# Pool stage of a two-block transformer kernel: group matrices on the weighted residual, and the norm's root and the shift put on at the eviction

**Profile.** The page is one execution under the profiler, slowest core; times in us unless marked ns, Lnnn a source line. Parts: engine busy times, 40 slices in busy tenths (PEclk is TensorE's granted clock), DMA queues, the critical chain, the costliest instruction groups (busy, mean ns, idle before and its releaser), DMA issues.

```text
span 2641.2 us, 27017 instructions
## 1 busy us (share of the span) xinstructions
PE 2517.8 (95%) x10690; PEld 1923.6 (73%) x10690; DVE 1698.4 (64%) x2154; ACT 966.5 (37%) x1274; POOL 103.3 (4%) x186
## 2 busy tenths in 40 slices
PE   7998869999998999999999999999999999999997
PEld 4884338788887788887774578888877646788886
DVE  7886587865656855668985585555699755733334
ACT  4324334422424422333654342222346543422221
POOL 0111000000000000000000000000000000000000
PEclk9998779999999999999999899999999999999998
DMA  7461002455552454553221025554522210223222
GB/s 281 153 232 40 16 16 104 133 178 188 181 171 88 138 180 168 176 167 112 89 81 46 25 96 167 170 182 153 178 103 83 68 36 33 84 97 98 96 91 77
DMA packets 66423, 315.36 MB, mean 119 GB/s; under 512 B 7127, under 2 KB 12631, under 8 KB 45304
## 3 DMA queue, kind: packets, MB, share of 16 engines
q1 hardware_dynamic: 41240, 222.39, 24.4%
q0 software_dynamic: 25056, 91.24, 10.6%
HBM read 311.50 MB, written 2.10 MB: 119 GB/s over the span
## 4 chain that ended last, share of the span: by engine, by line
PE 84%; DVE 11%; ACT 1%; issue 1%; DMA 1%; SPq 0%; DVEq 0%; ACTq 0%
PE psum L556 24%; PE psum L557 23%; PE psum L558 23%; PE psum L875 2%; DVE rstd L1354 1%; DVE squares L1402 1%; PE psum L894 1%; DVE x_lo L1397 1%; PE psum L689 1%; PE psum L904 1%; PE psum L748 1%; PE psum L893 1%; DVE w_lo L1503 1%; DMA big<-in_ada_first 1%; PE psum L926 1%
## 5 line engine op out<-in xcount | busy, mean ns | idle before, releaser
L556 PE MATMUL psum<-x_hi,w_hi 128*128 128x512 f32 x1968 | 782.8, 398 | 15.8 <-DVE squares L1452 10.7
L557 PE MATMUL psum<-x_lo,w_hi 128*128 128x512 f32 x1968 | 768.0, 390 | 0.0
L558 PE MATMUL psum<-x_hi,w_lo 128*128 128x512 f32 x1968 | 767.9, 390 | 0.0
L1503 DVE TENSOR_TENSOR w_lo<-w_raw,w_hi 128x2048 fp32r<-128x2048 f32 (+1 forms) x192 | 418.8, 2181 | 340.4 <-ACT w_hi L1026 338.0
L1026 ACT ACTIVATE w_hi<-w_raw 128x2048 fp32r<-128x2048 f32 (+1 forms) x192 | 350.5, 1826 | 527.2 <-DMA w_raw<-in_w 526.9
L556 PEld LDWEIGHTS psum<-x_hi,w_hi 128*128 128x128 f32 x1968 | 370.9, 188 | 109.8 <-issue 22.5
L557 PEld LDWEIGHTS psum<-x_lo,w_hi 128*128 128x128 f32 x1968 | 370.9, 188 | 78.7 <-issue 5.3
L558 PEld LDWEIGHTS psum<-x_hi,w_lo 128*128 128x128 f32 x1968 | 370.5, 188 | 78.4
L556 PE MATMUL psum<-hidden_hi,w_hi 128*128 128x512 f32 x912 | 356.4, 391 | 0.0
L558 PE MATMUL psum<-hidden_hi,w_lo 128*128 128x512 f32 x912 | 354.9, 389 | 0.0
L557 PE MATMUL psum<-hidden_lo,w_hi 128*128 128x512 f32 x912 | 354.8, 389 | 0.0
(11 more groups left out here) (387 smaller groups left out, 2565.5 us busy)
## 6 DMA issues: line engine op xcount, KB each, us to landing
w_raw<-in_w SPq DMA_DIRECT2D x160, 1024.0 KB, 4.9
ada_w<-in_ada POOLq DMA_DIRECT2D x164, 512.0 KB, 4.0
w_raw<-in_w SPq DMA_DIRECT2D x32, 704.0 KB, 4.1
big<-in_ada_first SPq DMA_DIRECT2D x12, 768.0 KB, 14.2
big<-in_ada POOLq DMA_DIRECT2D x10, 512.0 KB, 5.7
extra<-in_w_uq SPq DMA_DIRECT2D x8, 384.0 KB, 3.1
residual<-in_xT SPq DMA_DIRECT2D x2, 1024.0 KB, 9.6
cond_row<-in_c_row SPq DMA_DIRECT2D x4, 512.0 KB, 5.7
```

The lines of the kernel that those rows point to most:

```text
L556: mm(o, w_h, x_h, start=first, stop=False)
L557: mm(o, w_h, x_l, start=False, stop=False)
L558: return mm(o, w_l, x_h, start=False, stop=last)
L1503: v.tensor_tensor(wl[:, r, 0:n], raw[:, r, 0:n], wh[:, r, 0:n].bitcast(f32), ALU.subtract).then_inc(w_split.sem, 1)
```

**Timings so far.**

| what | value |
|---|---|
| time, median of 3 | 2642.93 us (2642.85 to 2646.84) |
| the profiled execution: its time, its span | 2643.06 us, 2641.2 us |
| TensorE busy in matmuls | 2517.8 us, 95% of the span |
| VectorE busy | 1698.4 us, 64% |
| ScalarE busy | 966.5 us, 37% |
| chain that ended last, by engine | TensorE 84%, VectorE 11%, ScalarE 1%, issue 1%, DMA 1% |
| where the pool lies in the span | about 810 to 856 us |

**Reference program.**

```python
h = h + gate_mlp * mlp(...)                                # end of the layer before
a = rmsnorm(h, norm1_g) * (1 + scale) + shift              # one root per token
for g, win in enumerate((2, 4, 8, 16)):                    # four groups of 256 channels
    mean = window_mean(a[..., group g], win)               # over tokens, clipped at both ends
    dlt[g] = mean - a[..., group g]
y[g] = dlt[g] @ pool_w[g]                                  # 256 x 256
h = h + gate * (y * pool_scale)
h = h + gate2 * mlp(rmsnorm(h, norm2_g) * (1 + scale2) + shift2)
```

**Change tried.** The residual times the norm's weight, without the root, is written by ScalarE to a tile of its own beside the squares, during the last product before the pool. The group matrices are applied to that. The sum of squares is brought to one number per token and partition by five small matmuls (the tokens of a block are the partitions there), the root is taken on a tile of 128 x 5, and inverted there. The shift passes through the group matrices as a row: VectorE sums the weight rows times the shift during the last product before, two matmuls with ones spread the sum over the partitions, and ScalarE copies it to SBUF. VectorE takes the result of the group matrices out of PSUM, times the root plus that row. The banks of PSUM and the moment at which the group matrices are loaded are changed accordingly.

```diff
@@ -193,6 +193,9 @@
         xz_at = cursor[0]
         xz = place("x_mod", [P, KD, T])
         xl = place("x_lo", [P, KD, T], f32r, at=xz_at)
+        pool_x = place("pool_x", [P, KD, T], at=first_at)
+        pool_w = place("pool_w", [P, 4, T], at=xz_at + 4 * 4 * T)
+        pool_acc = place("pool_acc", [P, 2, T], at=xz_at)
 
         raw_at = cursor[0]
         raw = place("w_raw", [P, RING, SLOT])
@@ -377,7 +380,9 @@
         pool_band = small[:, 0:5, :].rearrange("p a t -> p (a t)")[:, 0:len(POOL) * POOL_N * POOL_COLS]
         pool_band = pool_band.rearrange("p (g i n) -> p g i n", g=len(POOL), i=POOL_N)
         pool_z = big[:, 16:26, :].rearrange("p a t -> p (a t)").rearrange("p (i n) -> p i n", i=POOL_N)
-        pool_banks = ((0, 1, 2), (3, 4, 7))
+        pool_banks = ((1, 3, 4), (0, 2, 7))
+        pool_shift = big[:, 26:28, :].rearrange("p a t -> p (a t)")
+        pool_roots = cols[:, 16:16 + POOL_N]
         block = ctx.enter_context(nc.Block())
 
 
@@ -459,11 +464,13 @@
             eng.wait_ge(S("angles2").sem, 1)
             load(small[:, 0:5, :].rearrange("p a t -> p (a t)")[:, 0:len(POOL) * POOL_N * POOL_COLS], a["pool_band"], "pool_loaded")
             load_stage(mlp1[2])
-            load_stage(mlp1[3])
+            for s in range(4):
+                load_slot(mlp1[3], s)
+            load(pool_w[:], a["pool_w"].rearrange("p (a n) -> p a n", a=4), "pool_w_loaded")
+            load_stage(mlp1[3], 4)
             load_slot(mlp2[0], 0)
             load_slot(mlp2[0], 1)
             eng.wait_ge(slot_done.sem, stages[9].slot0)
-            load(big[:, 12:16, :], a["pool_w"].rearrange("p (a n) -> p a n", a=4), "pool_loaded")
             eng.wait_ge(ada_read.sem, LATE_N + MODS_N)
             load(cond_row[:], a["c2_row"], "row_loaded")
             for st in mlp2:
@@ -807,27 +814,37 @@
             products(mixed[4], xh, xl)
             mlp(mlp1)
 
-            row_sums()
-            eng.wait_ge(L("pool_loaded").sem, L("pool_loaded").next(me, 2))
+            eng.wait_ge(L("pool_loaded").sem, L("pool_loaded").next(me))
+            eng.wait_ge(L("pool_w_loaded").sem, L("pool_w_loaded").next(me))
+            eng.wait_ge(S("pool_accs").sem, len(POOL))
+            for j in range(2):
+                mm(B(5 + j), ones[:], pool_acc[:, j, :], start=True, stop=True).then_inc(S("pool_shift_out").sem, 1)
 
             def pool_mix(g):
 
-                eng.wait_ge(S("pool_shifted").sem, 2 * g + 2)
+                eng.wait_ge(S("pool_raw").sem, 2 * g + 2)
                 if g >= 2:
-                    eng.wait_ge(S("pool_turned").sem, 3 * (g - 1))
+                    eng.wait_ge(S("pool_turned").sem, POOL_N * (g - 1))
                 for i in range(POOL_N):
                     for k in range(2):
-                        at = (2 * g + k) * 256
                         ins = mm(ps[:, pool_banks[g % 2][i // 2], i % 2 * 256:i % 2 * 256 + 256],
-                                 big[:, 2 * g + k, pool_from(i):pool_from(i) + P], big[:, 12 + at // T, at % T:at % T + 256],
+                                 pool_x[:, 2 * g + k, pool_from(i):pool_from(i) + P], pool_w[:, g, k * 256:k * 256 + 256],
                                  start=k == 0, stop=k == 1)
                     if i % 2 == 1 or i == POOL_N - 1:
                         ins.then_inc(S("pool_mixed").sem, 1)
 
+            def pool_sums():
+
+                eng.wait_ge(sum_added.sem, sum_added.next(me, KD - 1))
+                eng.wait_ge(S("pool_shift_read").sem, 2)
+                for i in range(POOL_N):
+                    ins = mm(ps[:, 5, i:i + 1], t1[:, pool_from(i):pool_from(i) + P], ones[:, 0:1], start=True, stop=True)
+                me.count(ins.then_inc(S("ssq_ready").sem, 1), S("ssq_ready"))
+
             def pool_window(n):
 
                 g = n // 2
-                eng.wait_ge(S("pool_turned").sem, 3 * (g + 1))
+                eng.wait_ge(S("pool_turned").sem, POOL_N * (g + 1))
                 eng.wait_ge(S("pool_used").sem, max(0, n - 1))
                 for i in range(POOL_N):
                     to = pool_cols(i)
@@ -836,6 +853,7 @@
                 me.count(ins.then_inc(S("pool_out").sem, 1), S("pool_out"))
 
             pool_mix(0)
+            pool_sums()
             for g in range(len(POOL)):
                 if g + 1 < len(POOL):
                     pool_mix(g + 1)
@@ -974,7 +992,7 @@
 
                 act(warm[:], eps12[:], ACT.Sqrt)
 
-            def tile_part(m, site=None):
+            def tile_part(m, site=None, to_pool=False):
 
                 before = sum_added.seen.get("scalar", 0)
                 if site is merged:
@@ -989,6 +1007,8 @@
                     act(sq[:, m % 2, :] if m else t1[:], h[:, m, :], ACT.Square).then_inc(part_squared.sem, 1)
                 if site:
                     act(unscaled(site)[0][:, m, :], h[:, m, :], ACT.Copy, scale=gain[:, m:m + 1]).then_inc(part_hi.sem, 1)
+                if to_pool:
+                    act(pool_x[:, m, :], h[:, m, :], ACT.Copy, scale=gain[:, m:m + 1]).then_inc(S("pool_raw").sem, 1)
                 if m == KD - 1:
                     sum_added.next(me, 2 * (KD - 1) if site is merged else KD - 1)
 
@@ -1068,7 +1088,7 @@
                         angle_sine(st, s)
                         if st is section[-1]:
                             eng.wait_ge(taken.sem, st.taken0 + s + 1)
-                            tile_part(s, site)
+                            tile_part(s, site, section is mlp1)
                         elif st.name == "up":
                             if g not in site_of:
                                 eng.wait_ge(slot_done.sem, g + 1)
@@ -1223,26 +1243,15 @@
             scaled_his(sites[0])
             mlp(mlp1)
 
-            root()
-            for k in range(KD):
-                eng.wait_ge(S("pool_scaled").sem, k + 1)
-                act(big[:, k, :], big[:, k, :], ident_f, bias=mods[:, 1, k:k + 1]).then_inc(S("pool_shifted").sem, 1)
-
-            def pool_turn(g):
-
-                for j, bank in enumerate(pool_banks[g % 2]):
-                    eng.wait_ge(S("pool_mixed").sem, 3 * g + j + 1)
-                    n = min(2, POOL_N - 2 * j)
-                    act(pool_z[:, 2 * j:2 * j + n, g * 256:(g + 1) * 256], B(bank, n * 256).rearrange("p (i n) -> p i n", n=256),
-                        ACT.Copy).then_inc(S("pool_turned").sem, 1)
-
-            pool_turn(0)
-            for g in range(len(POOL)):
-                if g + 1 < len(POOL):
-                    pool_turn(g + 1)
-                for n in (2 * g, 2 * g + 1):
-                    eng.wait_ge(S("pool_used").sem, n + 1)
-                    tile_part(n, sites[1])
+            for j in range(2):
+                eng.wait_ge(S("pool_shift_out").sem, j + 1)
+                act(big[:, 26 + j, :], B(5 + j), ACT.Copy).then_inc(S("pool_shift_read").sem, 1)
+            eng.wait_ge(S("root_used").sem, S("root_ready").raised)
+            eng.wait_ge(S("ssq_ready").sem, S("ssq_ready").next(me))
+            me.count(act(pool_roots, ps[:, 5, 0:POOL_N], ACT.Sqrt, bias=eps6, scale=1.0 / D).then_inc(S("root_ready").sem, 1), S("root_ready"))
+            for n in range(KD):
+                eng.wait_ge(S("pool_used").sem, n + 1)
+                tile_part(n, sites[1])
             scaled_his(sites[1])
             mlp(mlp2, merged)
             for l in range(2):
@@ -1598,6 +1607,18 @@
                                 part_sum(s, site)
                         rotary2(st, s)
                         modulation(st, s)
+                        if st is mlp1[3] and 3 <= s < 3 + len(POOL):
+                            pool_shifts(s - 3)
+
+            def pool_shifts(g):
+
+                eng.wait_ge(L("pool_w_loaded").sem, 16)
+                acc = pool_acc[:, g // 2, g % 2 * 256:g % 2 * 256 + 256]
+                me.count(v.tensor_scalar(acc, pool_w[:, g, 0:256], mods[:, 1, 2 * g:2 * g + 1], None, ALU.mult).then_inc(me.done.sem, 1), me.done)
+                eng.wait_ge(*me.own())
+                me.count(v.scalar_tensor_tensor(acc, pool_w[:, g, 256:512], mods[:, 1, 2 * g + 1:2 * g + 2], acc,
+                                                ALU.mult, ALU.add).then_inc(S("pool_accs").sem, 1), S("pool_accs"))
+                eng.wait_ge(*me.own())
 
             def add_out(st, gate, site):
 
@@ -1933,19 +1954,33 @@
             eng.wait_ge(ada_read.sem, LATE_N + MODS_N)
             me.count(v.tensor_tensor(gainc[:], mods[:, 1, 16:24], V("pool_scale", 0, 8), ALU.mult).then_inc(me.done.sem, 1), me.done)
             eng.wait_ge(*me.own())
-            inverse_root()
-            for k in range(KD):
-                me.count(v.scalar_tensor_tensor(big[:, k, :], h[:, k, :], gain[:, k:k + 1], rstd[:], ALU.mult, ALU.mult).then_inc(S("pool_scaled").sem, 1), S("pool_scaled"))
-            eng.wait_ge(*me.own())
-            root_free()
+            eng.wait_ge(S("pool_raw").sem, KD)
             gains(gain[:, :], mods[:, 1, 32:40], V("norm2_g1", 0, 8))
```

(31 more changed lines are left out.)

**After the run.** Change in run time: -0.23%.

| what | before | after |
|---|---|---|
| median of 13 executions | 2642.85 us (2635.24 to 2646.84) | 2636.59 us (2630.84 to 2640.84) |
| ratio after to before, 95% interval | | 0.9977 (0.9968 to 0.9987) |
| the profiled execution: time, span | 2643.06 us, 2641.2 us | 2640.84 us, 2639.1 us |
| last residual tile ahead of the pool (VectorE starts) | 809.83 us | 809.93 us |
| sum of squares behind the pool (TensorE starts) | 855.40 us | 845.69 us |

The kernel is faster by 6.3 us (0.23%, interval 0.13% to 0.32%). The pool stage, from the last residual tile to the next sum, shrank from 45.57 to 35.76 us, by 9.8. In the profiled executions 7.6 of them were lost again behind that sum, in code that the change does not touch.

The account below looks back on a forecast made before the run. The prediction took a serial chain to bound the pool and TensorE, 84% of the chain, to carry its gain onward: the fifth tile's update near 836.3 instead of 845.46, 9.1 us less, giving 2633.8 us, range 2631.0 to 2637.4.

Parts of the forecast that it names:

- TensorE goes on at once: Ahead of the pool's group matrices: TensorE continues at 809.9 us, with two shift matmuls of together 1.7 us first.
- The first groups run at full pace: Pool's group matrices: without the idle stretch all four groups run at 4.37 us, where the first two took 11.37.
- The small sums and the root: In the pool: five narrow matmuls for the sum take 1.1 us, and the first root is ready by about 817.5.
- The evictions on VectorE: Pool results: 20 operations at 0.48 us, 9.6 in all, mostly beside the matrices; fifth tile's update begins near 836.3.
- The rival: Pool evictions: all 9.6 us lie serially on VectorE and eat the gain, 2643.4 us; within 0.2% was given 0.09.
- The tail: End of the pool: VectorE's residual tiles up to the next sum of squares stay at 9.94 us.
- The gain is carried to the end: Behind the pool: TensorE, 84% of the chain, carries the 9.1 us saved to the kernel's end.

**Why the prediction was right, and where it missed.**

The main cause of the outcome: group matrices that need neither the root nor the shift start 8.2 us earlier and at full clock, which shortens the pool stage from 45.57 to 35.76 us, by 9.8. Two runs, told below, show that the early start and the clock make this gain: one keeps the clock up in the kernel before, the other holds the matrices back in the changed kernel. The medians show 6.3 of the 9.8 us. In the profiled pair the larger part of what was lost behind the pool, 4.7 of 7.6 us, lies around stretches in which TensorE's clock fell to half in an attention section that the change does not touch. That the same explains the 3.5 us missing in the medians is likely but not shown: with the waits of all three attention sections filled with matmuls that nobody reads, the medians of the two kernels were 9.9 us apart, uncertain by about 3.

Point by point:

- **TensorE goes on at once.** Foretold was a start of the matrices behind about 1.7 us of shift sums, at 811.6. They started at 811.61, behind 1.72 us; before it was 819.81.
- **The first groups run at full pace.** Foretold were 4.37 us for each group; they took 4.32 and 4.42, where the first two together had taken 11.37. That this was the clock, and not a wait for input, was shown by the kernel before with matmuls of constants in the idle stretch ahead of the matrices: the granted clock from 812 to 824 us rose from 0.61 to 1.00 and the two groups took 8.87 us.
- **The small sums and the root.** Foretold were 1.1 us for the sums and a root by about 817.5. The sums took 1.01, and the inversion of the 128 x 5 tile ended at 817.59, in 0.19 us where the full tile had taken 3.35.
- **The evictions on VectorE.** Foretold were 0.48 us each, by ScalarE's ratio of 256 to 512 columns. They took 0.476. They ran beside the matrices but for the last five, and the fifth tile's update began at 835.59, where 836.3 was foretold; this is where the stage gained 9.8 us in place of 9.1. The rival, in which all 9.6 us of evictions lie serially on VectorE, did not come about: of the 20 only those five, 1.98 us, stand on the chain.
- **The tail.** 9.94 us were foretold, 10.10 measured; the release of the root moved into it with 0.16 us.
- **The gain is carried to the end.** This step missed. The prediction took it that TensorE, with 84% of the chain, carries what is gained in the pool to the end, 9.1 us in all. In the pool it was 9.8, but in the profiled pair 2.2 us were left at the end, and 6.3 in the medians. The error was to treat the time of the other stages as given. In the first attention section of the second block the clock was halved for about 14 us in the kernel before and 20 in the changed one, and the lead fell from 9.4 to 4.7 us there. A further 1.6 us went between 1864 and 1916 us at full clock, where TensorE waited 4.6 us in place of 3.0 for a sum of squares behind a weight transfer. Nothing of the changed code behind the pool need be the cause: with the waits of both attention sections of the second block filled with matmuls that nobody reads, both kernels took the same time from the pool's sum to the end (1783.4 and 1782.3 us, one trace of each). The measured 2636.59 us lie within the foretold range only because it reaches up to 2637.4; the prediction gave no reason for a loss outside the pool, so that part is luck.

The overlap itself, the matrices running while the sums are still made, is less than half of the gain. With the matrices held until the small root was inverted, the stage took 39.90 us, 4.1 more than in the changed kernel, and 1.6 of these are the clock. The other 5.7 of the 9.8 us come without the overlap: 4.8 from the shorter serial part ahead of the matrices (5.19 us in place of 9.98) and 1.0 from a clock that fell for less.

The Trainium skill, "TensorE: Matmul & The Clock Gate", section "Part 1: The HAM clock gate", says that TensorE is held at half clock unless recent activity releases it, and names two levels, 1.2 and 2.4 GHz. The traces agree: 0.50 and 0.51 of full speed in the slow stretches of the changed kernel's attention, 1.00 between them. The section also says that the gate does not restart with the kernel, so that the slow part of one kernel varies from run to run. The traces agree as far as they go: one code reached the last residual tile ahead of the pool at 801, 807 and 810 us in different executions.

What stays open: why the medians show less than the stage. One pair of traces tells where its own loss lay, not where it lies in most executions. The shortfall came back wherever the first block's attention was left as it was. With the second block's attention filled in both kernels, the medians differed by 5.9 us. With the matrices held behind the small root, the stage was 5.7 us shorter than in the kernel before and the median 0.9. In the kernel before with matmuls in the idle stretch, the stage was 2.5 us shorter and the median 1.4 us longer. This last kernel has none of the changed code, which points away from that code as the cause; but the intervals of these two runs end just short of the gain in the stage (5.3 and 2.4 us), and chance is not excluded.

The mean granted clocks of the executions cannot settle it, as the record of the clock can miss a stretch. In the trace of the kernel before it reads 1.00 from 30 to 50 us, in that of the changed kernel 0.58; yet in both the same 16 matmul records at 39.2 us took 2.67 us, where they took 1.47 in an execution whose clock was up by then.

**What to carry to other kernels.**

Move a per-token factor and a per-channel shift behind a matmul that acts on another axis: the matmul then need not wait for the norm, the root becomes one number per partition, and the idle stretch, which here cost 2.5 us of clock as well, goes away. Sum such a gain in its own stage from the rows, and check it there, stage start to stage end; here it did not all reach the end of the kernel. When the time moves less than the stage did, match the two traces instruction by instruction, see where the lead is lost, and look there at the granted clock and at the waits for transfers. Then compare the medians of many executions before you name the cause, as one pair of traces shows one pair of executions.

**What the runs showed of the hardware that was not expected.**

- The clock fell in a section where TensorE was busy 25.41 of 27 us (1450 to 1477 us, at 1.00) and where its largest idle gap ahead of the fall at 1477 was 1.17 us:

```profile
1464.66 0.44 PE L944 MATMUL psum<-ident,big 128*128 128x128 f32 x2 [0.28 <-DVE big L2090]
1475.59 0.44 PE L944 MATMUL psum<-ident,big 128*128 128x128 f32 x2 [1.17 <-DVE big L2090]
```

- Filling TensorE's waits in the second block's attention with matmuls that nobody reads kept the clock up and made the kernel before faster, 0.9979 (0.9966 to 0.9993); filling the first block's attention too made it slower than it is without any, 1.0038 (1.0024 to 1.0052).
- Waits of 1.46 and 0.80 us ahead of the matrices, in the kernel with the overlap undone, were followed by half clock as well: 10.37 us for what takes 8.74 at full clock.
